# Hybrid decoder step on eight cores: small inputs, side outputs, x, the attention bias and the pooling arranged anew

**Profiler page.** How to read it: one execution, slowest core, us unless ns; L and a number is a source line. 1 busy time by engine, 2 the same in 40 slices (tenths; PEclk the granted TensorE clock), 3 DMA queues, 4 the chain that set the end, 5 groups by cost and what they waited for, 6 DMA issues and landing times.

```text
span 230.0 us, 6254 instructions; the slowest of 8 cores (223.3 to 230.0 us)
## 1 busy us (share of the span) xinstructions
PE 185.7 (81%) x2645; PEld 175.5 (76%) x2645; DVE 174.7 (76%) x239; ACT 143.6 (62%) x211; POOL 97.2 (42%) x103
## 2 busy tenths in 40 slices
PE   1595459999979499739957957999999899999960
PEld 0373459899979498619957957899999799999950
DVE  2280199858796599774998699999999999767524
ACT  5340374499565596645954757888889876758310
POOL 7400052099998875892930896000000202323302
PEclk9999759999999999976999999999999999999997
DMA  6999869999798999999997248899999999996002
GB/s 155 279 200 301 304 173 174 273 319 337 137 254 209 291 332 317 338 338 345 348 341 299 98 113 255 247 306 326 324 331 345 324 350 320 311 336 250 0 3 97
DMA packets 19076, 59.81 MB, mean 260 GB/s; under 512 B 2297, under 2 KB 4481, under 8 KB 19048
## 3 DMA queue, kind: packets, MB, share of 16 engines
q1 hardware_dynamic: 18296, 58.33, 81.2%
q0 software_dynamic: 608, 1.05, 2.4%
q10 hardware_dynamic: 144, 0.03, 0.1%
HBM read 58.50 MB, written 0.91 MB: 258 GB/s over the span
## 4 chain that ended last, share of the span: by engine, by line
PE 41%; DVE 29%; DMA 9%; issue 8%; ACT 4%; POOL 4%; SPq 2%; DVEq 0%; ACTq 0%
DVE w_lo L619 15%; PE ps L894 12%; PE ps L895 11%; PE ps L896 11%; DMA ring<-in_weights 9%; DVE w_lo L610 8%; POOL mix L397 2%; PE ps L903 2%; DVE large L837 2%; ACT w_hi L461 2%; POOL mix_p L393 2%; PE ps L1019 1%; SPq L293 1%; PE ps L978 1%; DVE rs L788 1%
## 5 line engine op out<-in xcount | busy, mean ns | idle before, releaser
L461 ACT ACTIVATE w_hi<-ring 128x1024 f16<-128x1024 f32 (+1 forms) x72 | 99.3, 1384 | 26.5 <-DMA ring<-in_weights 25.3
L894 PE MATMUL ps<-x_own,w_hi 128*128 128x136 f16 (+1 forms) x416 | 77.3, 226 | 15.6 <-issue 7.7
L895 PE MATMUL ps<-x_own,w_hi 128*128 128x136 f16 (+1 forms) x416 | 77.2, 226 | 0.6 <-issue 0.6
L896 PE MATMUL ps<-x_own,w_lo 128*128 128x136 f16 (+1 forms) x416 | 77.1, 226 | 0.0
L610 DVE SCALAR_TENSOR_TENSOR w_lo<-ring,w_hi 128x1024 f16<-128x1024 f32 x44 | 58.6, 1348 | 21.2 <-ACT w_hi L461 21.2
L619 DVE SCALAR_TENSOR_TENSOR w_lo<-ring,w_hi 128x2048 f16<-128x2048 f32 x28 | 65.3, 2345 | 5.3 <-ACT w_hi L461 5.3
L894 PEld LDWEIGHTS ps<-x_own,w_hi 128*128 128x128 f16 x416 | 41.3, 99 | 18.1 <-issue 11.7
L894 PE MATMUL ps<-large,w_hi 128*128 128x136 f16 x256 | 45.6, 223 | 1.1 <-DVE large L839 1.1
L895 PE MATMUL ps<-large,w_hi 128*128 128x136 f16 x256 | 45.6, 223 | 0.0
L896 PE MATMUL ps<-large,w_lo 128*128 128x136 f16 x256 | 45.6, 223 | 0.0
L895 PEld LDWEIGHTS ps<-x_own,w_hi 128*128 128x128 f16 x416 | 41.4, 99 | 0.8 <-issue 0.8
(11 more groups left out here) (184 smaller groups left out, 329.7 us busy)
## 6 DMA issues: line engine op xcount, KB each, us to landing
ring<-in_weights SPq DMA_DIRECT2D x106, 512.0 KB, 11.1
x<-in_x_t SPq DMA_DIRECT2D x4, 264.0 KB, 5.5
large<-bias_by_distance SPq DMA_DIRECT2D x2, 512.0 KB, 9.4
out_y_t<-h SPq DMA_DIRECT2D x2, 272.0 KB, 2.2
inv_cnt<-in_inv_count POOLq DMA_DIRECT2D x1, 272.0 KB, 17.5
w_grp<-in_w_pool_grp POOLq DMA_DIRECT2D x1, 256.0 KB, 18.5
kx_t<-in_k_cache_t POOLq DMA_DIRECT2D x1, 64.0 KB, 10.8
v_cache<-in_v_cache POOLq DMA_DIRECT2D x1, 64.0 KB, 11.2
```

The source lines that it names most:

```text
L461: act.activation(w_hi[:, i % PAIRS:i % PAIRS + count, :], ring[:, n % SLOTS:n % SLOTS + count, :], ACT.Copy, scale=W_SCALE).then_inc(hi_r, ...
L894: pe.matmul(out, wh, ah, start=first, stop=False)
L895: pe.matmul(out, wh, al, start=False, stop=False)
L896: return pe.matmul(out, wl, ah, start=False, stop=last)
```

**Timings so far.**

| what | value |
|---|---|
| timed runs before | 232.04 and 240.78 us |
| the profiled execution | 231.88 us, span of its slowest core 230.0 us (the others 223.3 to 228.4) |
| PE / DVE / ACT / POOL busy | 185.7 / 174.7 / 143.6 / 97.2 us |
| moved in the span | 59.81 MB, mean 260 GB/s |
| transfers of weights | 106, 512 KB each, 11.1 us from issue to landing (median) |
| chain that ended last | PE 41%, DVE 29%, DMA 9%, issue 8%, ACT 4%, POOL 4% |

**Reference program.**

```python
def project_in(x, g_pre, w_in, b_in):
    u = rms_norm(x, g_pre) @ w_in + b_in
    return jnp.split(u, SPLITS, axis=-1)          # q, k, v, up, gate a, gate p
def rel_bias(dist, table):
    b = table[rel_bucket(dist)]                    # 32 buckets, one value per head
    ...
def window_attention(q, k, v, valid, bias, sinks):
    s = jnp.einsum('bnqkgd,bnskd->bnkgqs', q, k) * (HEAD_DIM ** -0.5) + bias
    s = jnp.where(valid[None, :, None, None], s, NEG_INF)
    m = jnp.maximum(jnp.max(s, axis=-1, keepdims=True), sink)
    p = jnp.exp(s - m)
    p = p / (jnp.sum(p, axis=-1, keepdims=True) + jnp.exp(sink - m))
    return jnp.einsum('bnkgqs,bnskd->bnqkgd', p, v)
def pool_mix(ext, start_pos, w_grp, scale):        # ext: 15 earlier rows, then the new ones
    cs = jnp.cumsum(jnp.pad(ext, ((0, 0), (1, 0), (0, 0))), axis=1)
    for g, w in enumerate((2, 4, 8, 16)):          # one window per group of 128 channels
        ...
        cnt = jnp.minimum(pos + 1, w)
        parts.append((hi[..., c] - lo) / cnt)
    z = jnp.concatenate(parts, axis=-1) - ext[:, POOL_STATE:]
    return jnp.einsum('btgc,gcd->btgd', z, w_grp) * scale
def finish_layer(...):
    m = jax.nn.sigmoid(ga) * (attn_o @ w_attn_up) + jax.nn.sigmoid(gp) * (pool_z @ w_pool_up)
    h = x + rms_norm(m @ w_out, g_post_mix)
    f = jnp.square(jax.nn.relu(rms_norm(h, g_pre_mlp) @ w_mlp_up)) @ w_mlp_down
    return h + rms_norm(f, g_post_mlp)
```

**Modification.** The attention bias is laid out row by row on the host and comes in one transfer of 1 MB after the sixth weight; the table, the one-hot product, the write and the gathers go. The small inputs (key and value cache, pooling state, counts, group weights, bias of the decoding rows) are one tile, `board`, which comes in one transfer after the seventh weight; the sinks are columns of `vec`, which SyncE's queue issues first. x comes in two transfers, not four, and ScalarE's order of squares and scalings follows them. The side outputs are parts of `board` and leave in one transfer, issued after the last weight. Pooling scales its rows by 1/2 to 1/16 ahead of the window sums, subtracts ext from the sums by two groups at a time, and computes the first 15 rows again with the right count.

```diff
 V_GPRE2 = V_GPOST + KD
 V_GPOST2 = V_GPRE2 + KD
 V_PS = V_GPOST2 + KD
-V_PAST_NEG = V_PS + PT_
-V_PAST = V_PAST_NEG + 1
-NVEC = V_PAST + 1
+V_PAST = V_PS + PT_
+V_SINK = V_PAST + 1
+V_SINK_S = V_SINK + HEADS
+NVEC = V_SINK_S + 1
+
+
+B_V0 = 0
+B_K = KVW
+B_V1 = B_K + XW
+B_TAIL = B_V1 + KVW
+B_KX = B_TAIL + 2 * PT_ * PSTATE
+B_VC = B_KX + KXW
+B_STATE = B_VC + KVW
+B_CNT = B_STATE + PT_ * PSTATE
+B_GRP = B_CNT + PT_ * PSTATE
+B_BIAS_S = B_GRP + PT_ * P
...
-        k_t = sb("k_t", [P, XW])
-        kx_t = sb("kx_t", [P, KXW])
+        board = sb("board", [P, B_ALL])
+        k_t, kx_t = board[:, B_K:B_K + XW], board[:, B_KX:B_KX + KXW]
         v_t = sb("v_t", [P, XW])
-        v_rows = sb("v_rows", [P, 2, KVW])
-        v_cache = sb("v_cache", [P, KVW])
+        v_rows = board[:, 0:2 * B_V1].rearrange("p (b n) -> p b n", b=2)[:, :, 0:KVW]
+        v_cache = board[:, B_VC:B_VC + KVW]
+        tails = board[:, B_TAIL:B_KX].rearrange("p (a t n) -> p a t n", a=2, t=PT_)
+        state_in_t = board[:, B_STATE:B_CNT].rearrange("p (t n) -> p t n", t=PT_)
+        first_cnt = board[:, B_CNT:B_GRP].rearrange("p (t n) -> p t n", t=PT_)
+        w_grp = board[:, B_GRP:B_BIAS_S].rearrange("p (t n) -> p t n", t=PT_)
         v_new = sb("v_new", [T_NEW, KVW])
-        table = sb("table", [BUCKETS, HEADS])
...
+        bias_s = board[0:HEADS * T_NEW, B_BIAS_S:B_ALL]
+        sink = vec[:, V_SINK:V_SINK + HEADS]
+        sink_s = vec[0:HEADS * T_NEW, V_SINK_S:V_SINK_S + 1]
...
+        ext_w = sb("ext_w", [P, PT_, EW])
         win = sb("win", [P, 2, PT_, EW])
-        mean = sb("mean", [P, PT_, R])
-        inv_cnt = sb("inv_cnt", [P, PT_, R])
-        z = sb("z", [P, PT_, R])
+        mean = sb("mean", [P, 2, 2, PSTATE])
+        z = sb("z", [P, PT_, EW - PSTATE])
         z_up = sb("z_up", [P, 2, PT_, R], f16)
-        w_grp = sb("w_grp", [P, PT_, P])
...
-            for i in range(4):
-                sp.dma_start(x[:, 2 * i:2 * i + 2, :], I["x_t"][:, 2 * i:2 * i + 2, :]).then_inc(x_in[i], 16)
+            sp.dma_start(vec[:, :], I["vectors"]).then_inc(vec_in, 16)
+            for i in range(2):
+                four = slice(KD // 2 * i, KD // 2 * (i + 1))
+                sp.dma_start(x[:, four, :], I["x_t"][:, four, :]).then_inc(x_in[i], 16)
             for n in range(N_UNITS):
                 before = n - SLOTS
                 if before >= 0 and before in DIRECT:
@@ -291,56 +306,39 @@
 
                     sp.wait_ge(lo_r, SPLIT_NO[before] + 1)
                 sp.dma_start(ring[:, n % SLOTS, :], I["weights"][n]).then_inc(w_in[n % SLOTS], 16)
...
-                if n == DIST_OUT_AFTER:
-                    sp.wait_ge(dist_r, 1)
-                    sp.dma_start(dist_dram, by_dist[:, :, :]).then_inc(dist_out, 16)
-                if n == BIAS_IN_AFTER:
-                    sp.wait_ge(dist_out, 16)
-                    for c in range(2):
-                        sp.dma_start(bias[:, :, c * WIN:(c + 1) * WIN], bass.AP(tensor=dist_dram.tensor, offset=c * (FY + WIN),
-                                     ap=[[1, P], [2 * FY, HEADS], [1, WIN]])).then_inc(bias_in, 16)
-                    sp.dma_start(bias_s[:, :], bass.AP(tensor=dist_dram.tensor, offset=FY + WIN - T_NEW,
-                                 ap=[[2 * FY, HEADS], [1, T_NEW], [1, KXW]])).then_inc(bias_s_in, 16)
+                if n == BIAS_AFTER:
+                    sp.dma_start(bias.rearrange("p h n -> p (h n)"), I["bias"]).then_inc(bias_in, 16)
+                if n == BOARD_AFTER:
+                    sp.dma_start(board[:, B_KX:B_ALL], I["board"]).then_inc(board_in, 16)
+
+            sp.wait_ge(tails_r, 2)
+            sp.wait_ge(v_kept, 1)
+            sp.dma_start(O["board"], board[:, B_OUT0:B_OUT1]).then_inc(side_out, 16)
             for half in range(2):
...
+            sp.wait_ge(side_out, 16)
             sp.wait_ge(y_out, 16 * 2)
...
-            pool.dma_start(table[:, :], I["rel_bias_table"]).then_inc(tab_in, 16)
...
-            pool.dma_start(sink[:, :], I["attn_sinks"].to_broadcast([P, HEADS])).then_inc(sink_in, 16)
-            pool.dma_start(sink_s[:, :], I["sink_rows"]).then_inc(sink_in, 16)
-
-            pool.dma_start(kx_t[:, 0:WIN], I["k_cache_t"]).then_inc(kc_in, 16)
-            pool.dma_start(v_cache[:, :], I["v_cache"]).then_inc(vc_in, 16)
-            pool.dma_start(ext[:, :, E_NEW:E_NEW + PSTATE], I["state_t"]).then_inc(state_in, 16)
-            pool.dma_start(inv_cnt[:, :, :].rearrange("p t n -> p (t n)"),
-                           I["inv_count"].to_broadcast([P, PT_ * R])).then_inc(cnt_in, 16)
-            pool.dma_start(w_grp[:, :, :], I["w_pool_grp"][0].rearrange("t c d -> c t d")).then_inc(grp_in, 16)
...
+            pool.wait_ge(board_in, 16)
             pool.tensor_copy(kx_t[:, WIN:], k_t[:, C_NEW:XW]).then_inc(kv_r, 1)
...
             pool.wait_ge(freed["D"], order[U_UP + PT_ - 1])
             pool.wait_ge(vec_in, 16)
-            pool.wait_ge(state_in, 16)
-
+            chained(pool.tensor_copy(ext[:, :, E_NEW:E_NEW + PSTATE], state_in_t))
             chained(pool.tensor_scalar(ext[:, :, 0:PSTATE], ext[:, :, 0:PSTATE], column(V_PAST), None, ALU.mult))
-            pool.dma_start(O["up_tail_t"], ext[:, :, E_NEW - PSTATE:E_NEW]).then_inc(side_out, 16)
-            pool.dma_start(O["state_t"], ext[:, :, EW - PSTATE:EW]).then_inc(side_out, 16)
-            pool.wait_ge(cnt_in, 16)
-            src = ext
+            pool.tensor_copy(tails[:, 0, :, :], ext[:, :, E_NEW - PSTATE:E_NEW]).then_inc(tails_r, 1)
+            pool.tensor_copy(tails[:, 1, :, :], ext[:, :, EW - PSTATE:EW]).then_inc(tails_r, 1)
+
+            for t in range(PT_):
+                scaled_up = pool.tensor_scalar(ext_w[:, t, :], ext[:, t, :], 0.5 ** (t + 1), None, ALU.mult)
+            chained(scaled_up)
+            src = ext_w
             for t in range(PT_):
                 lo, half = 2 ** (t + 1) - 1, 2 ** t
                 dst = win[:, t % 2, :, :]
                 chained(pool.tensor_tensor(dst[:, t:, lo:], src[:, t:, lo:], src[:, t:, lo - half:EW - half], ALU.add))
-                for c0, e0, n in ((0, PSTATE, P), (P, E_NEW + PSTATE, T_NEW)):
-                    chained(pool.tensor_tensor(mean[:, t, c0:c0 + n], dst[:, t, e0:e0 + n], inv_cnt[:, t, c0:c0 + n], ALU.mult))
-                    chained(pool.tensor_tensor(z[:, t, c0:c0 + n], mean[:, t, c0:c0 + n], ext[:, t, e0:e0 + n], ALU.subtract))
                 src = dst
-            pool.sem_inc(z_r, 1)
-
-
-            pool.wait_ge(v_turned, 2)
-            pool.dma_start(O["k_block_t"], k_t[:, C_BLK:C_NEW]).then_inc(side_out, 16)
-            pool.dma_start(O["v_block"], v_rows[:, 1, :]).then_inc(side_out, 16)
-            pool.wait_ge(kc_in, 16)
-            pool.wait_ge(vc_in, 16)
-            pool.dma_start(O["k_sample_t"], kx_t[:, T_NEW:KXW]).then_inc(side_out, 16)
-            pool.dma_start(O["v_sample"][0:WIN - T_NEW, :], v_cache[T_NEW:WIN, :]).then_inc(side_out, 16)
-            pool.dma_start(O["v_sample"][WIN - T_NEW:WIN, :], v_new[:, :]).then_inc(side_out, 16)
+            for i in range(2):
+                groups = slice(i, PT_, 2)
+                pool.tensor_tensor(z[:, groups, :], win[:, i, groups, PSTATE:EW], ext[:, groups, PSTATE:EW], ALU.subtract).then_inc(z_r, 1)
+                chained(pool.tensor_tensor(mean[:, i, :, :], win[:, i, groups, PSTATE:2 * PSTATE], first_cnt[:, groups, :], ALU.mult))
+            pool.wait_ge(z_r, 2)
+            for i in range(2):
+                groups = slice(i, PT_, 2)
+                pool.tensor_tensor(z[:, groups, 0:PSTATE], mean[:, i, :, :], ext[:, groups, PSTATE:2 * PSTATE], ALU.subtract)\
+                    .then_inc(z_r, 1)
 
...
-                act.wait_ge(x_in[i], 16)
-                act.activation(sq[:, 2 * i:2 * i + 2, :], x[:, 2 * i:2 * i + 2, :], ACT.Square).then_inc(sq_r, 1)
-                act.activation(gx[:, 2 * i + 1, :], x[:, 2 * i + 1, :], ACT.Copy, scale=column(V_GPRE + 2 * i + 1)).then_inc(gx_odd, 1)
+            for half in range(2):
+                act.wait_ge(x_in[half], 16)
+                both = range(KD // 4 * half, KD // 4 * (half + 1))
+                for i in both:
+                    act.activation(sq[:, 2 * i:2 * i + 2, :], x[:, 2 * i:2 * i + 2, :], ACT.Square).then_inc(sq_r, 1)
+                for i in both:
+                    act.activation(gx[:, 2 * i + 1, :], x[:, 2 * i + 1, :], ACT.Copy, scale=column(V_GPRE + 2 * i + 1)).then_inc(gx_odd, 1)
             act.wait_ge(sums, 1)
             act.activation(root[:, :], ps[:, 3, 0:XW], ACT.Sqrt, bias=eps[:, :], scale=1.0 / D).then_inc(rooted, 1)
...
             dve.tensor_scalar(scaled[:, S_PS:S_PS + PT_], vec[:, V_PS:V_PS + PT_], A_SCALE, None, ALU.mult).then_inc(scaled_r, 1)
 
             for i in range(KD // 2):
-                dve.wait_ge(x_in[i], 16)
...
                 dve.tensor_tensor(sq_sum[:, i, :], sq[:, 2 * i, :], sq[:, 2 * i + 1, :], ALU.add).then_inc(sq_add, 1)
 
-            dve.wait_ge(dist_p, 1)
```

(141 more changed lines are left out.)

9 lines of the change are left out of this document (removed).

**Effect.** The edit saved 2.3% of the run time.

The change makes the kernel faster: 225.39 to 226.41 us in six undisturbed executions against 230.03 to 232.04 us in three of the kernel before; the ratio is 0.977, 95% interval 0.9726 to 0.9814, or 5.3 us of 231. Its time and direction hold; the gain came out smaller than forecast, and of its two terms neither came as argued.

The account below looks back on a forecast made before the run. It took one chain through ScalarE, VectorE and TensorE, started by weight delivery, to bound the kernel: 232 less 5.5 (start), less 2.5 (pooling), plus 0.5 (x) gives 224.5 us, range 219.5 to 230.

Parts of the forecast that it names:

- its two terms: Less 5.5 us from an earlier start of the weight chain, and less 2.5 us from GpSimd's pooling in the middle.
- the direction: Whole kernel: faster by over 2% at chance 0.78, within 2% at 0.18, slower by over 2% at 0.04.
- The half us allowed for x in two pieces: At the start: x in two pieces may cost up to 1 us, entered in the sum as plus 0.5.
- the bias table's trip to memory: At the head: the queue issuing weights stands still from 22.32 to 29.20 us, then issues bias gathers until 35.57.
- the start moves ahead by 5.5 us: At the head: without round trip and gathers, 6.4 MB near 305 GB/s take about 21 us, not 26.5.
- 1.5 MB stand ahead of the seventh weight: At the head: bias and small inputs, about 1.5 MB in long rows, still come before the seventh weight.
- That part should carry to the end: Head to end: the 5.5 us earlier start should last, since each later step waits for the one before.
- 2.5 us from shorter pooling: In the middle: GpSimd's pooling shortens by 4 to 6 us, counted as 2.5 because TensorE also waits there for weights.
- hides under the last products: At the end: the output sent in one transfer is hidden under the last products.

**Why the prediction was only partly right.**

**The main cause.** The change makes the kernel 5.3 us faster (ratio 0.977, 0.9726 to 0.9814). What it stands on is the delivery of weights near 60 to 75 us. Shortly before, the kernel before issues two side outputs of 30 KB each, the last 15 pooling rows of both parts, in 1,024 pieces of 60 bytes (128 partitions, 4 groups, 15 values, twice). While they are under way the weights nearly stop. With these two put back into the changed kernel the rate on core 0 in three windows of 4 us from 62 to 74 us was 67, 134 and 106 GB/s in place of 294, 340 and 356. Its slowest core took 242.89 us in place of 236.75 on the same chip, on which the kernel before took 242.85: by the slowest core the whole gain went. The mean spans rose by 6.4 us on cores at full clock (over 0.92 in the mean of a span; 10 cores of each kernel), and by 2.0 us on those near 0.85, where the kernel before had taken 4.8 us more: there the rest of the gain stayed. All three numbers include 1.7 us that GpSimd needs to issue the two. The change copies these rows into a tile and sends all side outputs in one transfer with 2.6 KB a row, at 192 us. That it is the small pieces, and not GpSimd's queue or a store as such, is argued and not tested: the kernel before sends four more outputs, of 60 to 64 KB in rows of 512 bytes, on the same queue at 79 to 82 us, and its rate is 332 and 317 GB/s in the two slices from 80.5 us; no run sent the gathered rows in the middle.

**What the second limit does.** With the weights delivered, GpSimd's chain (normalizing, pooling, z) sets the middle: with the old pooling put back in the changed kernel, and 272 KB of counts with it, the cores at full clock took 225.4 us in place of 222.0. With the new pooling alone in the kernel before they took 226.7, and without it 226.9. The parts don't add up, since whichever of the weights and GpSimd comes last sets the time: each alone finds the other in its place. For the pooling the two runs show this; and with the two outputs moved as well the first mix operation came at 81.5 us in place of 85.7, though on another chip. For the outputs one side is open: with nothing but their move in the kernel before, its slowest core took 239.44 us in place of 242.85, but its cores at full clock 229.6 in place of 227.0.

**Right: the direction, and that nothing is won or lost behind the middle.** From GpSimd's first mix operation to the end both kernels need 142 us. The half us allowed for x in two pieces was near: ScalarE's square root of the sums starts at 13.13 us in place of 12.80.

**Wrong: what makes the start late.** The forecast laid the late start on the bias table's trip to memory, for which the queue of the weights stands still from 22.32 to 29.20 us, and took from the rates that "the start moves ahead by 5.5 us". The number holds: TensorE's first product of a split unit moved from 28.0 to 22.3 us in the mean of eight cores, by 5.7 (31.42 to 23.06 on the core whose rows were read). The reason does not, and so that is in part luck. That unit is the fourth weight, and the kernel before has issued its first six by 9.05 us:

```profile
2.57 6.48 SPq L293 DMA_DIRECT2D ring<-in_weights  x6
```

With the bias from the host and nothing else changed the start came at 26.9 us, 1.1 of the 5.7. In the five profiled kernels that leave the small inputs in nine transfers on GpSimd's queue it lies at 26.7 to 28.0 us, in the six profiled executions of kernels that bring them in one transfer, after the seventh weight or later, at 22.0 to 22.7. So what held it back goes with these inputs, which came beside the first weights. The two pieces of x and the vectors on the weights' queue changed with them, and no run parts the three. Nor do 1.5 MB stand ahead of the seventh weight, as the forecast had it: the bias does, 1 MB, and the board behind it.

**Wrong: "That part should carry to the end".** It did not. The seventh weight waits behind the bias and the eighth behind the board: ScalarE waits 4.60 and 1.76 us for them, and TensorE is busy for only 1.49 of the 4 us from 28 to 32. Then seven of eight cores are granted 1.2 GHz in place of 2.4 for most of 32 to 40 us. The kernel before had such a stretch as well, but earlier and shorter on most cores, with seven of them at 0.50 to 0.61 from 28 to 32 us. When normalizing starts, 3.6 us are left on the core whose rows were read and 1.5 us in the mean of eight (42.9 to 41.4). The bias from the host alone took 231.88 and 231.98 us against 230.96: no gain at all. The windows of the changed kernel, first core 3, then core 0 (the columns are busy us of PE, PEld, DVE, ACT and POOL, then clock, DMA share and GB/s):

```profile
28.00:32.00 4.00, 1.49 (x24) 1.29 (x21) 3.21 (x7) 3.06 (x4) 0.00 (x0) 1.00 1.00 349
32.00:36.00 4.00, 4.00 (x14) 3.42 (x15) 3.20 (x12) 1.29 (x2) 0.00 (x0) 0.54 1.00 336
36.00:40.00 4.00, 4.00 (x26) 2.85 (x25) 2.47 (x16) 3.18 (x12) 0.00 (x0) 0.50 0.98 333
...
28.00:32.00 4.00, 1.46 (x14) 1.18 (x12) 4.00 (x9) 3.15 (x3) 0.00 (x0) 1.00 1.02 343
32.00:36.00 4.00, 4.00 (x42) 3.31 (x41) 3.93 (x21) 1.31 (x6) 0.00 (x0) 1.00 0.99 349
36.00:40.00 4.00, 4.00 (x58) 4.00 (x56) 2.42 (x18) 4.00 (x15) 1.70 (x2) 1.00 1.02 324
```

Core 0 idles as long, keeps its clock, starts to normalize at 38.30 in place of 42.62 and ends at 218.4 us in place of 223.5; 0.8 us of this was there when the scores began (31.18 and 31.99). The time is that of the slowest core, and so that of a core with the half clock. Why one core keeps the clock after the same idle time and another does not stays open.

**Wrong for its reason: 2.5 us from shorter pooling.** The middle gave 3.0 us (the mean of the first mix operation moved by 4.5, of which 1.5 were the head's), near the 2.5 forecast. But pooling itself, put at 4 to 6 us shorter, became 3.2 us shorter on the core read (20.3 to 17.1), and the forecast took the side outputs for something that "hides under the last products" and never asked what they cost where they had stood. Without their move the shorter pooling is worth nothing, as the kernel before with the new pooling alone shows. The rows that told it were there: the slices of 137 GB/s at 57.5 us and of 209 at 69 stood in the rates that were read. The windows of the kernel before show the same stretch, here on core 3 with the issue of its first output, then on core 2:

```profile
60.17 0.79 POOL L361 DMA_DIRECT2D out_up_tail_t<-ext  x1 [0.30 <-POOL ext L360]
58.00:62.00 4.00, 4.00 (x57) 3.72 (x55) 2.47 (x3) 2.39 (x5) 3.70 (x4) 1.00 0.66 99
62.00:66.00 4.00, 3.39 (x58) 3.22 (x56) 3.97 (x6) 2.67 (x5) 3.61 (x6) 1.00 0.94 288
66.00:70.00 4.00, 3.23 (x38) 3.08 (x36) 4.00 (x5) 1.68 (x4) 3.69 (x5) 1.00 1.15 148
70.00:74.00 4.00, 4.00 (x62) 3.71 (x60) 2.01 (x3) 2.42 (x5) 3.59 (x6) 1.00 0.85 219
...
52.55 0.79 POOL L361 DMA_DIRECT2D out_up_tail_t<-ext  x1 [0.30 <-POOL ext L360]
58.00:62.00 4.00, 4.00 (x44) 3.71 (x44) 2.67 (x3) 1.38 (x3) 3.76 (x4) 1.00 0.94 127
66.00:70.00 4.00, 0.20 (x4) 0.02 (x1) 2.58 (x3) 1.46 (x3) 3.58 (x6) 0.77 1.14 134
```

A share of 1.15 with 148 GB/s is DMA engines busy with something other than weights. The first fall on core 3 begins at 59 us, before its own outputs are issued, when those of core 2 are under way; core 2 falls once more at 66 us, with those of core 3. The pairs 0 and 1, 4 and 5, 6 and 7 show their low stretches together in the same way, here and with the two outputs put back into the changed kernel. So a core seems to pay for its neighbour's pieces too. No run moved the outputs of one core alone, so this is not shown.

**The starting point.** The forecast took 7.5 us off 232; the three fastest executions of the kernel before lie at 230.03, 231.03 and 232.04. Measured from their middle the forecast was 6.5 us, the result 5.3.

**What the Trainium skill says of it.** "DMA: Bandwidth & Descriptors", Specifications, gives 512 bytes as the smallest transfer at line rate and says that the DMA engines do read-modify-write below it. The fall from about 330 to about 100 GB/s while pieces of 60 bytes are written agrees; whether it is the read-modify-write, no run here shows. The same page, Queues, rings and completion order, says that each engine takes the queues in turn, a packet at a time. That GpSimd's queue holds back the weights of SyncE's queue agrees with it.

**What to carry to other kernels.**

- Read the DMA share beside the GB/s: here a share near 1 with a third of the usual rate was a transfer in small pieces, which held back the queue of the weights. On one core 60 KB in 60-byte pieces, and perhaps the neighbour's 60 KB, kept some 2.8 MB of weights back over 12 us. Gather such rows in a tile first, and send them when nothing waits for weights.
- When two chains end within a few us of each other, cost each part of a change with the other limit in place; the whole can be worth more than its parts.
- Before a wait is laid on a pause of the queue, look whether the transfer waited for was issued ahead of the pause.
- Ask of a transfer brought forward which weight now stands behind it, and look at more than one core before a difference is priced.

**What was not expected of the hardware.**

- A write of 30 KB from GpSimd's queue, in rows of 60 bytes, took 12.8 and 14.6 us to land beside the weights' stream; side outputs of 64 KB in rows of 512 bytes took about 6 us in the kernel before.
- The same idle time of TensorE (2.5 of 4 us) ended at full clock on one core and at half on another, in one execution; the cores ended 5.1 us apart (218.4 and 223.5), 4.3 of it by the start of normalizing, behind 8 us at the half clock and part of the next 4.
- The rate of the weights fell on both cores of a pair at the same time, also on the one that had not yet issued small pieces: 127 GB/s on core 2 and 99 on core 3 from 58 to 62 us of the kernel before.
